# Product-key layer: the value sum starts with the last eight units, whose activations stay in SBUF

### What is the reference?

```python
act = gelu(einsum('td,tkd->tk', xt, peer_u[it]))      # 128 chosen experts per token
y   = einsum('tk,tkd->td', gt * act, peer_v[it])
h   = h + y
```

### Which lines change?

The value sum takes unit (m + 56) mod 64 at position m: units 56 to 63 first, then 0 to 55. `av` has eight buffers in place of four. The gelu of units 56 to 63 writes straight into `av`, and these units are neither stored nor fetched. The other 56 units are stored as before and fetched eight positions ahead. The gates of group 1 are fetched after the refill of position 0, and not in the last activation unit; the reread of x stands behind the refill of position 48, and not ahead of position 0.

```diff
@@ -2852,9 +2852,10 @@
 NBATCH = SD // GB
 PER_CHUNK = CT // GB
 NROW = 8
-VQ, NA = 4, 4
+VQ, NA = 4, 8
+N_KEPT = NG - NA
 FIRST_BACK = NG - 5
-FIRST_ACTS = ((), (0,), (1,), (2,), (3,))
+X_BACK = NG - 16
 GATES_TO = GATES_FROM + NBATCH // PER_STEP
 
 
@@ -2927,7 +2928,8 @@
     def weights(n):
         if n < NG:
             return a["peer_u"][n].rearrange("p (j d) -> p j d", j=GE)
-        return a["peer_v"][GE * (n - NG):GE * (n - NG + 1)].rearrange("j p d -> p j d")
+        unit = (n - NG + N_KEPT) % NG
+        return a["peer_v"][GE * unit:GE * (unit + 1)].rearrange("j p d -> p j d")
 
     def fetch_weights(sp, n):
         sp.dma_start(w[:, n % NW, :].rearrange("p (j d) -> p j d", j=GE), weights(n)).then_inc(w_in[n % NW].sem, 16)
@@ -3005,7 +3007,7 @@
         "coef_done", "coef_hi_done", "coef_lo_done", "y_mm", "added"))
     acts_kept, gates_kept, gates_in = ([core.sig(f"peer_{n}_even"), core.sig(f"peer_{n}_odd")] for n in (
         "acts_kept", "gates_kept", "gates_back"))
-    acts_in = [core.sig(f"part_in_{2 * i}") for i in range(NA)]
+    acts_in = [core.sig(f"part_in_{2 * i}") for i in range(4)] + [core.sig(f"w_in_{i}_{j}") for i in range(2) for j in range(2)]
     row_in = [core.sig(f"weight_rows_{i}") for i in range(NROW)]
     row_done, own_gelu = core.sig("peer_row_done"), core.sig("peer_own_gelu")
     own_added, out_done = core.sig("rows_added"), core.sig("rows_stored")
@@ -3055,17 +3057,19 @@
                 fetch_weights(sp, n)
 
             def fetch_acts(m):
-                if m >= NA:
-                    sp.wait_ge(coef_lo_done.sem, m - NA + 1)
-                if m >= NG - NA:
-                    sp.wait_ge(acts_kept[m % 2].sem, 16 * NG // 2)
-                sp.dma_start(av[:, m % NA], acts[:, GE * m:GE * (m + 1), :]).then_inc(acts_in[m % NA].sem, 16)
+                sp.wait_ge(coef_lo_done.sem, m - NA + 1)
+                if m == NA:
+                    for i in range(2):
+                        sp.wait_ge(acts_kept[i].sem, 16 * N_KEPT // 2)
+                sp.dma_start(av[:, m % NA], acts[:, GE * (m - NA):GE * (m - NA + 1), :]) \
+                    .then_inc(acts_in[m % NA].sem, 16)
 
             def fetch_gates(q):
                 if q >= 2:
                     sp.wait_ge(coef_done.sem, VQ * (q - 1))
+                first = (VQ * q + N_KEPT) % NG * GE
                 sp.dma_start(gv[:, q % 2].rearrange("p c j t -> p c (j t)"),
-                             gates[:, :, VQ * GE * q:VQ * GE * (q + 1), :].rearrange("p c j t -> p c (j t)")) \
+                             gates[:, :, first:first + VQ * GE, :].rearrange("p c j t -> p c (j t)")) \
                     .then_inc(gates_in[q % 2].sem, 16)
 
             sp.dma_start(iota[:], a["k_iota"]).then_inc(consts_in.sem, 16)
@@ -3079,20 +3083,14 @@
                     for q in range(2):
                         sp.wait_ge(gates_kept[q].sem, 16 * TC // 2)
                     fetch_gates(0)
-                if n > FIRST_BACK:
-                    for m in FIRST_ACTS[n - FIRST_BACK]:
-                        sp.wait_ge(acts_kept[m % 2].sem, 16 * ((n + 1 - m % 2) // 2))
-                        fetch_acts(m)
-                if n == NG - 1:
-                    fetch_gates(1)
-                sp.wait_ge(gelu_done.sem, GE * (n + 1))
-                sp.dma_start(acts[:, GE * n:GE * (n + 1), :], act_out[:, n % 2]).then_inc(acts_kept[n % 2].sem, 16)
+                if n < N_KEPT:
+                    sp.wait_ge(gelu_done.sem, GE * (n + 1))
+                    sp.dma_start(acts[:, GE * n:GE * (n + 1), :], act_out[:, n % 2]).then_inc(acts_kept[n % 2].sem, 16)
                 done = batches(n, 1)
                 if done and (done[-1] + 1) % PER_CHUNK == 0:
                     sp.wait_ge(gate_out.sem, done[-1] + 1)
                     sp.dma_start(gates[:, kept], tile[:, kept % 2]).then_inc(gates_kept[kept % 2].sem, 16)
                     kept += 1
-            sp.dma_start(x[:], scratch["x_kept"].rearrange("(t p) d -> p t d", p=P)).then_inc(x_back.sem, 16)
             for m in range(NG):
                 if m + NA < NG:
                     fetch_acts(m + NA)
@@ -3100,6 +3098,10 @@
                     fetch_gates(m // VQ + 2)
                 if m + NW < NG:
                     refill(NG + m + NW)
+                if m == 0:
+                    fetch_gates(1)
+                if m == X_BACK:
+                    sp.dma_start(x[:], scratch["x_kept"].rearrange("(t p) d -> p t d", p=P)).then_inc(x_back.sem, 16)
             for t in range(T):
                 if t == 0:
                     sp.wait_ge(own_added.sem, own_added.at(1))
@@ -3137,9 +3139,15 @@
 
             def gelu(n, j):
                 act.wait_ge(u_mm.sem, GE * n + j + 1)
-                if n >= 2:
-                    act.wait_ge(acts_kept[n % 2].sem, 16 * (n // 2))
-                nc.scalar.activation(act_out[:, n % 2, j, :], ps[:, 2 * (n % 2) + j, 0:SD], ACT.Gelu) \
+                if n >= N_KEPT:
+                    if n == N_KEPT and j == 0:
+                        act.wait_ge(gates_kept[0].sem, 16 * TC // 2)
+                    to = av[:, n - N_KEPT, j, :]
+                else:
+                    if n >= 2:
+                        act.wait_ge(acts_kept[n % 2].sem, 16 * (n // 2))
+                    to = act_out[:, n % 2, j, :]
+                nc.scalar.activation(to, ps[:, 2 * (n % 2) + j, 0:SD], ACT.Gelu) \
                     .then_inc(gelu_done.sem, 1)
 
             def scale_hot(b):
@@ -3339,7 +3347,10 @@
 
             def coefficients(m):
                 q, r = divmod(m, VQ)
-                dve.wait_ge(acts_in[m % NA].sem, acts_in[m % NA].at(16 * (m // NA + 1)))
+                if m < NA:
+                    dve.wait_ge(gelu_done.sem, GE * (N_KEPT + m + 1))
+                else:
+                    dve.wait_ge(acts_in[m % NA].sem, acts_in[m % NA].at(16 * (m // NA)))
                 dve.wait_ge(gates_in[q % 2].sem, 16 * (q // 2 + 1))
                 acts_by_chunk = av[:, m % NA].rearrange("p j (c t) -> p c j t", c=TC)
                 nc.vector.tensor_tensor(acts_by_chunk, acts_by_chunk, gv[:, q % 2, :, GE * r:GE * (r + 1), :], ALU.mult) \
```

### What does the profiler show before the change?

One profiled execution on the slowest core, in us unless ns is written; L12 is line 12 of the kernel. 1 busy time (PEld: TensorE's weight loads), 2 busy tenths in 40 slices (PEclk: granted clock), 3 DMA queues, 4 the chain that ended last, 5 costly groups with the idle time before them and its releaser, 6 DMA issues. The chain is left out here.

```text
span 3531.6 us, 47065 instructions
## 1 busy us (share of the span) xinstructions
PE 3303.5 (94%) x18017; PEld 2811.7 (80%) x18017; DVE 2558.8 (72%) x3697; ACT 1821.8 (52%) x2494; POOL 1169.5 (33%) x666
## 2 busy tenths in 40 slices
PE   7999789889999999995997999999999998899999
PEld 4988558678888888884776777889999997778787
DVE  3453565789999999995336845479988886788787
ACT  3322552568888888885222343333357872333332
POOL 0000310178888888870000000001023334334340
PEclk9999999999999999997998999999999999999999
DMA  5353113578888788874221202336568889999996
GB/s 194 127 171 124 52 49 109 197 247 262 265 268 261 259 268 266 268 252 146 92 76 36 77 13 72 125 126 234 188 242 335 337 333 399 352 371 365 354 368 225
DMA packets 260832, 751.22 MB, mean 213 GB/s; under 512 B 52769, under 2 KB 112945, under 8 KB 226177
## 3 DMA queue, kind: packets, MB, share of 16 engines
q1 hardware_dynamic: 179376, 574.97, 45.0%
q0 software_dynamic: 81232, 173.25, 15.1%
HBM read 795.67 MB, written 112.75 MB: 257 GB/s over the span
## 5 line engine op out<-in xcount | busy, mean ns | idle before, releaser
L2059 DVE TENSOR_TENSOR w_lo<-w_raw,w_hi 128x2048 fp32r<-128x2048 f32 x285 | 652.3, 2289 | 74.9 <-ACT w_hi L1898 70.2
L3119 POOL DMA_INDIRECT rows<-in_peer_u_rows,row_at x128 | 178.4, 1394 | 1226.7 <-DVE row_at L3295 802.2
L1898 ACT ACTIVATE w_hi<-w_raw 128x2048 fp32r<-128x2048 f32 x288 | 551.4, 1915 | 5.4 <-DMA w_raw<-in_e_w 3.9
L662 DVE TENSOR_TENSOR w_lo<-w,w_hi 128x1024 fp32r<-128x1024 f32 (+5 forms) x142 | 173.5, 1232 | 278.3 <-ACT w_hi L636 277.6
L3210 DVE TENSOR_TENSOR w_lo<-w_raw,w_hi 128x2048 fp32r<-128x2048 f32 x128 | 292.9, 2289 | 105.3 <-ACT w_hi L3130 104.6
L1530 PE MATMUL ps_peer<-peer_xT_hi,w_hi 128*128 128x384 f32 x1024 | 354.1, 346 | 12.4 <-DVE w_lo L3210 12.3
L1531 PE MATMUL ps_peer<-peer_xT_lo,w_hi 128*128 128x384 f32 x1024 | 344.6, 336 | 0.0
L1532 PE MATMUL ps_peer<-peer_xT_hi,w_lo 128*128 128x384 f32 x1024 | 344.4, 336 | 0.0
L636 ACT ACTIVATE w_hi<-w 128x1024 fp32r<-128x1024 f32 (+5 forms) x142 | 149.7, 1063 | 350.8 <-DMA w<-in_w_in 229.5
L1530 PE MATMUL ps_peer<-w_hi,coef_hi 128*128 128x512 f32 x768 | 302.0, 393 | 29.0 <-DVE w_lo L3210 26.9
L2272 PE MATMUL ps_gu<-w_hi,h2T_hi 128*128 128x512 f32 x792 | 318.1, 402 | 3.2 <-DVE h2T_lo L2077 2.4
(11 more groups left out here) (569 smaller groups left out, 8252.0 us busy)
## 6 DMA issues: line engine op xcount, KB each, us to landing
w_raw<-in_e_w SPq DMA_DIRECT2D x195, 1024.0 KB, 6.7
w_raw<-in_peer_u SPq DMA_DIRECT2D x64, 1024.0 KB, 6.0
w_raw<-in_peer_v SPq DMA_DIRECT2D x64, 1024.0 KB, 9.1
w<-in_w_in SPq DMA_DIRECT2D x60, 512.0 KB, 4.8
acts<-act_out SPq DMA_DIRECT2D x64, 384.0 KB, 6.7
gates<-gate_tile SPq DMA_DIRECT2D x6, 4096.0 KB, 17.0
gates_back<-gates SPq DMA_DIRECT2D x16, 1536.0 KB, 16.0
act_back<-acts SPq DMA_DIRECT2D x64, 384.0 KB, 10.7
```

The costliest lines, as they stand in the source:

```text
L1898: nc.scalar.activation(w_hi[:, slot(n), :], w_raw[:, slot(n), :], ACT.Copy).then_inc(hi_done.sem, 1)
L2059: nc.vector.tensor_tensor(w_lo[:, slot(n), :], w_raw[:, slot(n), :], w_hi[:, slot(n), :].bitcast(F32), ALU.subtract).then_inc(lo_done.sem, 1)
L3119: nc.gpsimd.indirect_dma_start(out=row(i), out_offset=None, in_=src, in_offset=bass.IndirectOffsetOnAxis(ap=row_at[:, which, k:k + 1], axi ...
```

### How long did it take before?

| | us |
|---|---|
| median of 3 runs | 3526.49 |
| profiled execution, span | 3531.6 |
| first half of the product-key layer (first matmul of unit 0 at 2318, last of unit 63 at 2969) | 651 |
| second half (2971 to 3528) | 557 |
| TensorE busy over the span | 3303.5 (94%) |

### Did it help?

The edit hardly moved the run time (-0.21%).

The changed kernel took 3516.12 us in the median of 12 runs against 3522.68 of before; ratio 0.9979, 95% interval 0.9969 to 0.9989. Forecast were 3509.1 us in 3498 to 3520. The sign held, and the time lies in the range, 7.0 us above the forecast. The gain did not come out: 17.4 us were forecast, and the ratio is worth 7.4 us. The time came as near as it did partly by luck, since the kernel before took 3522.68 us here and not the 3526.49 that the forecast counted from. Profile against profile the difference is 18.7 us, which became the first question.

What follows compares the result with a forecast made beforehand. TensorE's pace was taken as the bound, with DMA full and TensorE stalling at the switch. Gain 22.4 less 5 for x is 17.4 us: span 3531.6 to 3514.2, less 5.1, gives 3509.1 us, range 3498 to 3520.

Steps and rivals of the forecast that it cites:

- The long wait of position 3: At the switch to the value sum, weights landing after 27.41 us cost 15.5 us plus some 3 of clock; forecast loss 0.
- the prediction's walk: Step through the new queue from activation unit 60 to position 8, estimating each fetch's landing and TensorE's loss.
- Lost in the same stretch afterwards: 7.1 us: Waits left from activation unit 60 to position 8 after the change: 0.7 + 1.0 + 4.0 + 1.4 us.
- Gain 29.5 - 7.1 = 22.4 us: Gain at the switch: 29.5 us lost there before, less 7.1 us still lost after the change.
- 6.8 MB, 17 us at 405 GB/s: Transfers removed near the switch (stores, activation fetches, x), priced at the full DMA rate.
- x at position 48, 5 us: Cost of rereading x late in the sum: weights queued behind it land late, TensorE loses 5 us.
- The step taken from the Trainium skill's rule: SyncE's queue gets half, about 203 GB/s; weights behind x land after 22.7 us, 10.8 late; gain only 11.6 us.
- Rival B, bytes decide: DMA limits from 2903 to 3480, so only removed bytes count: 6.3 MB, 15.5 us, giving 3511 us; chance 0.12.
- Rival A: Late x hides and the switch runs nearly clean: 26 us gained, 3500 us; chance 0.18.
- C: x at position 48 blocks SyncE's queue and the clock falls: cost 18.5 us, 3522.6 us, or slower; chance 0.15.
- D: Second gates land late at the switch, after 22.4 us: 5 us more lost, 3514 us; chance 0.05.
- Its span is 5.1 us above the median: Offset from profiled span to median of runs, turning the forecast span of 3514.2 into 3509.1 us.

Runs made afterwards that it cites:

- e2: Kernel before with only x reread late, after the refill of position 48; 3523.85 us, ratio 0.9991.
- e3: Changed kernel with the reread of x put back ahead of position 0; 3518.14 us, ratio 0.9974 against the kernel before.
- e9: e5 with x reread in four pieces at positions 54 to 57, without the kept activations; 3507.65 us, ratio 0.9947 against the kernel before.
- e5: Kernel before with each gates fetch of four units split into three pieces at successive positions; 3512.79 us, ratio 0.9966.
- e7: e6 with x reread in four 512 KB pieces at positions 54 to 57; 3499.42 us, ratio 0.9930 against the kernel before.
- e4: Changed kernel run and profiled a second time, no edit; 3514.82 us, ratio 0.9970 against the kernel before.
- e6: Changed kernel with each gates fetch split into three pieces at successive positions; 3504.26 us, ratio 0.9939 against the kernel before.
- e11: Changed kernel run and profiled a third time, no edit; 3517.74 us, ratio 0.9969 against the kernel before.
- e10: e7 with second gates in three pieces at positions 0 to 2 and coef_low(0) ahead of three gathered rows; 3503.94 us, ratio 0.9934 against before.
- e1: Kernel before run and profiled a second time, no edit; 3523.08 us, ratio 0.9996.
- e12: Kernel before run and profiled a third time, no edit; 3523.70 us, ratio 0.9991.

### Why was the prediction right, and where it was off?

- **The long wait of position 3** was the largest piece, and it went. Shown by all three profiles of the changed kernel against three of before, and by e2, e3 and e9 to be the work of the removed transfers: x comes to 4.9 us (e2), 4.3 (e3 against the change) and 4.4 (e9 against e5), the kept activations to 11.4 (e3) and 8.6 (e9 against e7). That the gelu no longer waits for stores is not what did it: in unit 63 of before ScalarE waited 10.92 us for a store, and behind that another 2.86 us for the weights, which came last. In order of time:

```profile
2950.75 0.87 ACT L3142 ACTIVATE act_out<-ps_peer 128x384 f32<-128x384 f32 x2 [10.92 <-DMA acts<-act_out]
2954.48 1.91 ACT L3130 ACTIVATE w_hi<-w_raw 128x2048 fp32r<-128x2048 f32 x1 [2.86 <-DMA w_raw<-in_peer_u]
```

  A smaller part of the wait came back one position later: position 4 waits 2.6, 5.1 and 3.2 us in the three profiles, with a clock of 0.50 behind it that the prediction's walk did not have.
- **"Lost in the same stretch afterwards: 7.1 us"** measured 10.9 in the first profile (from 2927.9 to the end of position 8 at 3045.6, 117.7 less 106.8). Unit 63 was to lose nothing and lost 1.5. The start of the sum was given 1.0 and cost 2.24 and another 1.9, as position 0 took 10.04 us in place of 8.16 (8.46 in e4, where the clock stayed at 1.00). Position 4 was to lose nothing and lost 4.4: 2.6 of waiting, 1.8 by the clock. The 5.4 us that I had put on positions 5 to 8 did not come; they took 8.16 us each. The fall of the clock after short holes was missing from the walk.
- **"Gain 29.5 - 7.1 = 22.4 us"** is the term that failed: 15.8 us by the means of three profiles each. Of the 6.6 us between them 3.8 are the line above, and 2.3 are that the one profiled execution was worse than the mean of its kind at the switch (153.4 against 151.1). The removed bytes, "6.8 MB, 17 us at 405 GB/s", stood in the text as a remark and would have been the better estimate there.
- **x at position 48, 5 us.** 2.2 us by the means from 45 to 56 in the change, 4.8 to 7.2 with quiet surroundings. The mechanism is as told (weights behind x at 16.57 us in e6 and at 13.6 to 15.2 in the changed kernel, with x ahead of them in SyncE's queue, and ScalarE waiting 3.3 to 6.1 us at position 52 where 3 to 6 were forecast); x itself landed after 15.5 us, not 20 to 30. The step taken from the Trainium skill's rule (DMA: Bandwidth & Descriptors, Queues, rings and completion order), a landing of 22.7 us, was too late; the share read from the rows gave the closer one. Whether both queues had packets all that time, as the step supposed, no run shows.
- **Rival B, bytes decide**, is half true: at the switch the bytes price both parts within 1 us, in the steady stretch the same bytes cost 0 or 11 us by how they are cut (e5). **Rival A** falls with e6 and e7, **C** with all. **D** came by half in the change: the second gates, issued at 2976.26, were there some 16.5 us later, where the forecast counted 12 and D 22.4, and VectorE waited 2.5 us for them (5.1 and 2.4 in e4 and e11). But the weights of position 4, whose transfer stands behind them in the queue, came later still, and these held TensorE. In e10 D came whole. VectorE and ScalarE of the changed kernel in order of time:

```profile
2992.89 0.96 DVE L3356 TENSOR_TENSOR act_back<-act_back,gates_back 128x768 f32<-128x768 f32 x1 [2.48 <-DMA gates_back<-gates]
```

```profile
2998.51 1.92 ACT L3132 ACTIVATE w_hi<-w_raw 128x2048 fp32r<-128x2048 f32 x1 [3.78 <-DMA w_raw<-in_peer_v]
```

- **"Its span is 5.1 us above the median"** was taken as a constant offset. It was a bad draw: e1 and e12 have spans of 3521.8 and 3523.5, and the first profile of the changed kernel shows what lies between span and time, 3512.9 against 3514.66 us. By that the profiled execution of before was a run of about 3533, 11 above its median of 3522.68.

Open: the means of three spans differ by 11.9 us (3525.6 against 3513.7), which is 15.8 at the switch less 2.2 behind x and 1.7 in the other stretches. The runs give 7.4, 10.6 and 10.9 us by the three ratios, and the medians of e1 and e4, e12 and e11, timed side by side, differ by 8.3 and 6.0. With spans and runs that scatter by 10 us the difference may be chance; the size of the gain is known no better than 6 to 12 us.

### What carries over to other kernels?

Price a wait from more than one execution when its length hangs on a full DMA queue. Where engines and DMA were both near full, as at this switch, bytes removed over the full rate gave a sounder estimate of the gain (17 us for 15.8) than the walk through the waits (22.4). A large transfer costs by what stands behind it in the queue: cut it, and put the pieces where bytes are few, but not behind the fetches that its own reader cannot wait for.

### What did the runs show that I had not expected?

Cutting 1.5 MB fetches into three of 512 KB brought more (12 us, e5) than the change under study, though DMA moved the same bytes; the DMA rate of the stretch rose from 366 to 379 GB/s. And a hole of 2.24 us was followed by a granted clock of 0.50, but not every time. In e4 the same hole, 2.24 us at the start of the sum, and in e6 one of 2.26 left the clock at 1.00, while in e7 and e11 holes of 2.26 us there were followed by 0.50. The kernel before had 2.06 us at this place, with the clock at 1.00 behind it:

```profile
2968.00:2972.00 4.00, 1.94 (x10) 1.50 (x9) 4.00 (x7) 0.67 (x2) 3.48 (x2) 1.00 0.84 250
2972.00:2976.00 4.00, 4.00 (x19) 3.31 (x18) 4.00 (x6) 2.47 (x2) 3.41 (x2) 1.00 0.98 360
```

So the same kernel can lose or keep these 1.6 us (position 0 in 10.04 or 8.46 us) from one execution to the next, which is part of the scatter.
